# Pool products as three products of rounded parts, and the means ahead of the last gate unit

### Which function is being tuned?

```python
for g, w in enumerate((2, 4, 8, 16)):
    s = cs[:, P + 1:P + 1 + L, sl] - cs[:, P + 1 - w:P + 1 - w + L, sl]   # sum of the last w rows of u
    outs.append(s / cnt[None, :, None])                                   # cnt = min(pos + 1, w)
d = (concat(outs) - u).reshape(B, L, 4, 128)
z = einsum('blgc,gcd->blgd', d, w_pool)                                   # float32
o_pool = z * pool_scale
mixed = concat([o_attn * silu(g_attn), o_pool * silu(g_pool)])
y = mixed @ w_out
x = LN(alpha * x + gate * y) * ln_g + ln_b
```

### What does the change do?

The means and the pool weights are each split in a rounded high part and the rest, and a `z` unit is three products of these parts, accumulated in one bank. ScalarE makes the high parts (`mean_high`, just before the tanh of one gate unit of the group), VectorE the low parts (`mean_low`, just behind that unit's evacuation). `pool_mean` comes before the evacuation of the group's last gate unit, where it came behind it; for the last group it stays at gate unit 0, now behind `last_keys`. The residual gates get two buffers; the load of the sample rows waits for the last unit.

```diff
+MEAN_AT = {g: unit_index("gp", g, NCH - 1 if g != GROUPS[3] else 0) for g in GROUPS}
...
-    gateB = place("gateB", [P, 2, D], at=r_u)
+    gateP = place("gateP", [P, D], at=r_u)
+    gateS = place("gateS", [P, D], at=r_u + UB * 4)
+    dA = place("dA", [P, TOK], F32R, at=r_u + UB * 4)
+    dB = place("dB", [P, TOK], F32R, at=r_u + 2 * UB * 4)
...
+    def mean_buffers(g):
+        return (sB, dA, dB) if g % 2 == 0 else (sA, dB, dA)
...  SyncE
-            for s in range(NSEQ):
-                sp.dma_start(gateB[LS * s:LS * (s + 1), 1, :], g_rows[1 + s:2 + s, :].to_broadcast([LS, D])).then_inc(ld_gate, 16)
             sp.wait_ge(unit_done, LAST_PROJ + 1)
             sp.dma_start(lnG[:], ln_g.to_broadcast([P, D])).then_inc(ld_ln, 16)
             sp.dma_start(lnB[:], ln_b.to_broadcast([P, D])).then_inc(ld_ln, 16)
+            sp.wait_ge(unit_done, NU)
+            for s in range(NSEQ):
+                sp.dma_start(gateS[LS * s:LS * (s + 1), :], g_rows[1 + s:2 + s, :].to_broadcast([LS, D])).then_inc(ld_gate_s, 16)
...  TensorE
                 if kind == "z":
-                    pe.wait_ge(d_done, GROUPS.index(j) + 1)
-                    mm = pe.matmul(bank[:, 0:CW], wp[:, j, :], dd[:, cols(c)], start=True, stop=True)
+                    pe.wait_ge(dhi_done, GROUPS.index(j) + 1)
+                    pe.wait_ge(dlo_done, GROUPS.index(j) + 1)
+                    _, hi, lo = mean_buffers(j)
+                    pe.matmul(bank[:, 0:CW], wp_hi[:, j, :], hi[:, cols(c)], start=True, stop=False)
+                    pe.matmul(bank[:, 0:CW], wp_hi[:, j, :], lo[:, cols(c)], start=False, stop=False)
+                    mm = pe.matmul(bank[:, 0:CW], wp_lo[:, j, :], hi[:, cols(c)], start=False, stop=True)
...  ScalarE
+            def mean_high(g):
+                full, hi, _ = mean_buffers(g)
+                act.wait_ge(d_done, GROUPS.index(g) + 1)
+                act.activation(hi[:], full[:, 0:TOK], ACT.Copy).then_inc(dhi_done, 1)
...
+                if UNITS[n][0] == "gp" and MEAN_AT[UNITS[n][1]] == n:
+                    mean_high(UNITS[n][1])
                 evac_unit(n)
...  VectorE
+            def mean_low(g):
+                full, hi, lo = mean_buffers(g)
+                dve.wait_ge(dhi_done, GROUPS.index(g) + 1)
+                dve.tensor_tensor(lo[:], full[:, 0:TOK], hi[:].bitcast(F32), ALU.subtract).then_inc(dlo_done, 1)
...
                 kind, j, c = UNITS[n]
-                if UNITS[n] == ("gp", GROUPS[3], 0):
-                    pool_mean(j)
                 if n in TRANSPOSED_IN:
                     last_keys(2 * TRANSPOSED_IN[n])
                     last_keys(2 * TRANSPOSED_IN[n] + 1)
+                if kind == "gp" and MEAN_AT[j] == n:
+                    pool_mean(j)
                 if not any(n in units for units in WITHIN.values()):
                     evac_unit(n)
-                if kind == "gp" and c == NCH - 1 and j != GROUPS[3]:
-                    pool_mean(j)
+                if kind == "gp" and MEAN_AT[j] == n:
+                    mean_low(j)
```

More of the change, by code:

```diff
@@ L280, in hybrid_step @@
     sB = place("sB", [P, UW], at=r_u + 2 * UB * 4)
-    gateB = place("gateB", [P, 2, D], at=r_u)
+    gateP = place("gateP", [P, D], at=r_u)
+    gateS = place("gateS", [P, D], at=r_u + UB * 4)
+    assert D <= UB
+    dA = place("dA", [P, TOK], F32R, at=r_u + UB * 4)
+    dB = place("dB", [P, TOK], F32R, at=r_u + 2 * UB * 4)
+    assert TOK <= UB
     w_raw = place("w_raw", [P, RAW, KT, P])
@@ L306, in hybrid_step @@
     PT3b = place("PT3b", [P, 256], at=r_part + 768 * 4)
+    r_wp = top[0]
     wp = place("wp", [P, 4, P])
+    wp_lo = place("wp_lo", [P, 4, P], F32R, at=r_wp)
     vnew = place("vnew", [P, NSEQ, P])
@@ L312, in hybrid_step @@
     ident, sel, bT, psc, skp, sks = (consts[:, a:b] for a, b in CONST_PARTS)
[L313 to L316, removed]
+    r_front = region(4 * P * 4)
+    wp_hi = place("wp_hi", [P, 4, P], F32R, at=r_front)
+    cpad = place("cpad", [P, KT, 32], at=r_front)
+    thc = place("thc", [P, KT, 9], at=r_front + KT * 32 * 4)
+    shT = place("shT", [P, KT, 9], at=r_front + KT * 41 * 4)
+    s1T = place("s1T", [P, KT, 9], at=r_front + KT * 50 * 4)
+    assert KT * 59 <= 4 * P
     psc2 = place("psc2", [P, 4])
@@ L346, in hybrid_step @@
     sem = nc.alloc_semaphore
-    ld_c = sem("ld_c"); ld_small = sem("ld_small"); ld_cs = sem("ld_cs"); st_parts = sem("st_parts"); ld_parts = sem("ld_parts"); gate_sum = sem("gate_sum"); st_rows = sem("st_rows"); ld_gate = sem("ld_gate")
+    ld_c = sem("ld_c"); ld_small = sem("ld_small"); ld_cs = sem("ld_cs"); st_parts = sem("st_parts"); ld_parts = sem("ld_parts"); gate_sum = sem("gate_sum"); st_rows = sem("st_rows"); ld_gate = sem("ld_gate"); ld_gate_s = sem("ld_gate_s")
     ld_ada = [[sem(f"ld_ada{i}_{h}") for h in range(2)] for i in range(4)]
@@ L375, in hybrid_step @@
     yb_done = sem("yb_done")
+    wphi_done = sem("wphi_done"); wplo_done = sem("wplo_done"); dhi_done = sem("dhi_done"); dlo_done = sem("dlo_done")
     def keys_sets(i):
         return (PT1, PT2, PT3) if i % 2 == 0 else (PT1b, PT2b, PT3b)
+    def mean_buffers(g):
+        return (sB, dA, dB) if g % 2 == 0 else (sA, dB, dA)
     def cols(c):
@@ L534, in _ @@
             sp.wait_ge(st_rows, 16)
-            sp.dma_start(gateB[:, 0, :], g_rows[0:1, :].to_broadcast([P, D])).then_inc(ld_gate, 16)
-            for s in range(NSEQ):
-                sp.dma_start(gateB[LS * s:LS * (s + 1), 1, :], g_rows[1 + s:2 + s, :].to_broadcast([LS, D])).then_inc(ld_gate, 16)
+            sp.dma_start(gateP[:], g_rows[0:1, :].to_broadcast([P, D])).then_inc(ld_gate, 16)
             sp.wait_ge(unit_done, LAST_PROJ + 1)
@@ L707, in unit @@
                 if kind == "z":
-                    pe.wait_ge(d_done, GROUPS.index(j) + 1)
-                    pe.wait_ge(ld_small, 16)
-                    dd = sB if j % 2 == 0 else sA
-                    mm = pe.matmul(bank[:, 0:CW], wp[:, j, :], dd[:, cols(c)], start=True, stop=True)
+                    pe.wait_ge(wphi_done, 1)
+                    pe.wait_ge(wplo_done, 1)
+                    pe.wait_ge(dhi_done, GROUPS.index(j) + 1)
[4 more added lines that the diff above has]
+                    mm = pe.matmul(bank[:, 0:CW], wp_lo[:, j, :], hi[:, cols(c)], start=False, stop=True)
                 else:
@@ L1106, in _ @@
                     evac_ada(after[n])
+                if after.get(n) == 5:
+                    act.wait_ge(ld_small, 16)
+                    act.activation(wp_hi[:], wp[:], ACT.Copy).then_inc(wphi_done, 1)
                 if UNITS[n] == ("z", GROUPS[3], 0):
@@ L1393, in _ @@
                     link(dve.tensor_scalar(nss[:], sks[:], -1.0, None, ALU.mult))
+                if n == 12:
+                    dve.wait_ge(wphi_done, 1)
+                    dve.tensor_tensor(wp_lo[:], wp[:], wp_hi[:].bitcast(F32), ALU.subtract).then_inc(wplo_done, 1)
                 kind, j, c = UNITS[n]
-                if UNITS[n] == ("gp", GROUPS[3], 0):
-                    pool_mean(j)
                 if n in TRANSPOSED_IN:
@@ L1413, in _ @@
                     last_keys(NSTEP - 1)
-                row = 0 if t < TILES - 1 else 1
+                gate = gateP if t < TILES - 1 else gateS
                 w = slice(w0, w0 + n)
@@ L1418, in _ @@
                 if m == 0:
-                    dve.wait_ge(ld_gate, 16 * GROWS)
+                    dve.wait_ge(ld_gate, 16)
                     dve.wait_ge(whi_done, NBLK + KT)
+                if t == TILES - 1 and w0 == 0:
+                    dve.wait_ge(ld_gate_s, 16 * NSEQ)
                 if t >= 2 and w0 == 0:
                     dve.wait_ge(st_y[t % 2], 16 * (t // 2))
-                dve.tensor_tensor(r, proj_ps[:, (NU + m) % 3, 0:n], gateB[:, row, w], ALU.mult).then_inc(g_done, 1)
+                dve.tensor_tensor(r, proj_ps[:, (NU + m) % 3, 0:n], gate[:, w], ALU.mult).then_inc(g_done, 1)
                 dve.wait_ge(g_done, m + 1)
```

### Where does the old version spend its time?

One profiled execution on the slowest core, in us unless ns is written; L12 is line 12 of the kernel. 1 busy time (PEld: TensorE's weight loads), 2 busy tenths in 40 slices (PEclk: granted clock), 3 DMA queues, 4 the chain that ended last, 5 costly groups with the idle time before them and its releaser, 6 DMA issues.

```text
span 434.0 us, 6742 instructions
## 1 busy us (share of the span) xinstructions
PE 419.0 (97%) x2616; PEld 368.9 (85%) x2616; DVE 269.1 (62%) x535; ACT 128.3 (30%) x314; POOL 129.8 (30%) x103
## 2 busy tenths in 40 slices
PE   7799999999999999999999999999999999999993
PEld 3477888989999999898999998999978888888883
DVE  6655683411127667737666465685594988888875
ACT  3747632111210002434245162362481000000000
POOL 1268642202223210284241322521004333333300
PEclk9899999999999999999999999999999999999998
DMA  8999600608211311202100120102582122222231
GB/s 286 424 416 409 258 2 0 243 0 284 99 50 42 108 48 50 54 8 51 22 35 8 48 56 8 49 2 56 107 286 98 56 98 91 86 82 83 89 146 48
DMA packets 22824, 47.59 MB, mean 110 GB/s; under 512 B 11205, under 2 KB 13637, under 8 KB 21481
## 3 DMA queue, kind: packets, MB, share of 16 engines
q1 hardware_dynamic: 22792, 47.16, 31.4%
HBM read 41.71 MB, written 6.36 MB: 111 GB/s over the span
## 4 chain that ended last, share of the span: by engine, by line
PE 88%; DVE 4%; DMA 2%; ACT 2%; issue 1%; SPq 1%; POOL 1%; DVEq 0%; POOLq 0%; ACTq 0%
PE proj_ps L721 15%; PE proj_ps L723 15%; PE proj_ps L722 15%; PE proj_ps L855 8%; PE proj_ps L856 8%; PE proj_ps L857 8%; PE s_ps L585 3%; PE s_ps L761 3%; DMA wada<-w_ada 2%; PE s_ps L784 2%; PE proj_ps L711 2%; PE proj_ps L679 1%; PE proj_ps L666 1%; DVE wo_lo L1349 1%; PE proj_ps L667 1%
## 5 line engine op out<-in xcount | busy, mean ns | idle before, releaser
L721 PE MATMUL proj_ps<-h_hi,w_hi 128*128 128x384 f32 x384 | 133.7, 348 | 0.0
L723 PE MATMUL proj_ps<-h_hi,w_lo 128*128 128x384 f32 x384 | 129.3, 337 | 0.0
L722 PE MATMUL proj_ps<-h_lo,w_hi 128*128 128x384 f32 x384 | 129.3, 337 | 0.0
L1468 POOL TENSOR_TENSOR w_lo<-w_raw,w_hi 128x1024 fp32r<-128x1024 f32 x16 | 41.1, 2570 | 139.6 <-ACT w_hi L994 139.5
L721 PEld LDWEIGHTS proj_ps<-h_hi,w_hi 128*128 128x128 f32 x384 | 72.4, 189 | 2.9 <-issue 1.1
L722 PEld LDWEIGHTS proj_ps<-h_lo,w_hi 128*128 128x128 f32 x384 | 72.5, 189 | 0.8
L723 PEld LDWEIGHTS proj_ps<-h_hi,w_lo 128*128 128x128 f32 x384 | 72.4, 188 | 0.0
L855 PE MATMUL proj_ps<-wo_hi,m_hi 128*128 128x512 f32 (+1 forms) x152 | 58.8, 387 | 0.8 <-DVE mixed L1242 0.8
L856 PE MATMUL proj_ps<-wo_lo,m_hi 128*128 128x512 f32 (+1 forms) x152 | 58.5, 385 | 0.0
L857 PE MATMUL proj_ps<-wo_hi,m_lo 128*128 128x512 f32 (+1 forms) x152 | 58.4, 384 | 0.0
L1237 DVE SCALAR_TENSOR_TENSOR mixed<-th,proj_ps 128x384 f32<-128x384 f32 x24 | 13.3, 553 | 53.7 <-ACT th L1008 53.7
(11 more groups left out here) (193 smaller groups left out, 603.2 us busy)
## 6 DMA issues: line engine op xcount, KB each, us to landing
w_raw<-w_in SPq DMA_DIRECT2D x18, 512.0 KB, 5.4
wada<-w_ada SPq DMA_DIRECT2D x8, 1024.0 KB, 19.1
xs<-x_all SPq DMA_DIRECT2D x9, 512.0 KB, 8.4
xf<-x_all SPq DMA_DIRECT2D x9, 512.0 KB, 4.0
wada_late<-w_ada SPq DMA_DIRECT2D x2, 2048.0 KB, 8.0
y_out<-yr SPq DMA_DIRECT2D x8, 512.0 KB, 2.9
wo_raw<-w_out SPq DMA_DIRECT2D x4, 512.0 KB, 3.4
wo_rest<-w_out SPq DMA_DIRECT2D x4, 512.0 KB, 8.7
```

Source lines behind the costliest of these rows:

```text
L721: pe.matmul(bank[:, 0:CW], w_hi[:, w, k, :], hi, start=(k == 0), stop=False)
L722: pe.matmul(bank[:, 0:CW], w_hi[:, w, k, :], lo, start=False, stop=False)
L723: mm = pe.matmul(bank[:, 0:CW], w_lo[:, w, k, :], hi, start=False, stop=(k == KT - 1))
L1468: pool.tensor_tensor(w_lo[:, b % 2], w_raw[:, b % RAW], w_hi[:, b % 2].bitcast(F32), ALU.subtract).then_inc(wlo_done, 1)
```

### How fast was the old version?

| | |
|---|---|
| time, median of 3 runs | 435.41 us (435.06 to 436.1) |
| span of the profiled execution | 434.0 us |
| TensorE matmuls busy | 419.0 us, 97% |
| VectorE busy | 269.1 us, 62% |
| ScalarE busy | 128.3 us, 30% |
| GpSimd busy | 129.8 us, 30% |
| chain that ended last | PE 88%, DVE 4%, DMA 2%, ACT 2% |
| ScalarE, high parts of a weight block, 128x1024 (L994) | 1061 ns each |
| ScalarE, tanh of a gate unit, 128x384 (L1008) | 494 ns each |
| from 205 to 330 us: TensorE, VectorE busy | 124.1 and 82.1 of 125 us |
| granted TensorE clock from 205 to 330 us | 1.00 of full |

### What was expected?

TensorE was taken to bound the kernel nearly everywhere, but VectorE where the last pool group ends. Delay 3.2 us less 2.0 gained, plus up to 0.8 in the group before: 1.2 to 2.0 slower, 436.9 us, range 434.5 to 438.8.

### What happened to the run time?

The kernel now needs 1.1% more time.

The changed kernel takes 439.82 us (median of 5 runs, 439.24 to 440.91) against 435.11 us before (434.3 to 436.1). The ratio is 1.0113, with a 95% interval of 1.0100 to 1.0126: 4.7 us slower. The profiled execution spans 437.5 us, where the one of before spanned 434.0.

What follows compares the result with a forecast made beforehand.

Steps and rivals of the forecast that it cites:

- What bounds the place: At the last pool group, VectorE without a gap until 322.88 us releases the first output product; its delay delays all that follows.
- The delay on that chain: Last group, mean behind key copies: mean 1.7, high parts 1.2, tanh 0.45, evacuation 0.55, low parts 1.35; 3.2 us later.
- The gain on TensorE: Pool units: three rounded products 0.52 us against 0.745 plain; 0.22 saved each, 2.7 for twelve, 2.0 before the last mean.
- The wait at the third group: In the group before the last, the same chain probably ends up to 0.8 us after its first pool unit could run.
- The sum: Whole kernel: 3.2 us delay less 2.0 gained, plus up to 0.8 at the group before; 1.2 to 2.0 us slower.
- The way to the other side: Last group: steps overlap better, VectorE's chain slips only 1.35 us, 2.7 us saved win; 434.1 us (faster by over 0.2%: 0.15).

### Why the prediction had the direction right and the size wrong

The prediction was 436.9 us, 1.8 us slower, within 434.5 to 438.8; measured were 439.82 us, 4.7 us slower.

**The main cause of the 4.7 us** lies at the last pool group and where the output begins. With the last group alone put back (plain products, no splits, its mean ahead of the key copies) the kernel took 435.12 us, as before the change. Two costs make it up: VectorE's chain reaches the output 2.8 us later, and TensorE's clock is at its lower level for 3.4 us behind the wait, which costs 1.5 us more.

**What bounds the place: right.** The prediction said that VectorE, not TensorE, sets the start of the output. With only the last mean moved ahead of VectorE's key copies (copies out of PSUM that it makes for attention), 1.8 us left VectorE's chain, the output started 1.8 us earlier and the kernel took 436.89 us.

**The delay on that chain: near.** Laid out step by step (mean, high parts, tanh, evacuation, low parts) it came to 3.2 us; it is 2.85 us in the trace. The mean behind the copies and the splits make it together. With the order changed and nothing split the kernel took 434.72 us, since the mean then fits into VectorE's wait for ScalarE's tanh ahead of the gate evacuation.

**The gain on TensorE: mis-sized, about twice too large.** The prediction took 0.22 us for each unit, from a piece of the chain of waits with two plain products in 1.49 us. That piece holds a start-up gap beside the products: two plain products that follow the matmul ahead without one end 1.29 us behind it. Issuing nine of them twice cost 6.09 us, 0.68 each; issuing nine units of three rounded products twice cost 5.23 us, 0.58 each. The gain is 0.10 us for a unit by these times and 0.12 by the ends of the matmuls in the traces, so 0.9 to 1.1 us instead of 2.0 ahead of the last group. The Trainium skill ("FP8 and Floating Point Precision", TensorE Precision Notes) says that true FP32 takes four passes through the array; 0.68 us beside 0.17 us for one product of rounded parts agrees. An estimate from these four passes against three products gives a gain of a quarter of the plain price, 0.17 us at most, and not 0.22.

**The wait at the third group: right, a little short.** The prediction named up to 0.8 us for which TensorE would wait for the third group's low parts; it is 1.04 us and eats the gain of nine units. With the low parts ahead of the gate evacuation and the last group plain the wait fell to 0.20 us and the kernel took 434.13 us.

**The clock: missing altogether, and with it 1.5 us.** The prediction moved the start of the output as if the products behind it kept their pace. The idle stretch grew from 0.78 to 3.36 us, and the granted clock was 0.52 over the next 3.4 us, with a product every 0.43 us instead of every 0.23. Six idle matmuls in the stretch took 1.8 us off the changed kernel (437.98 us) though the output started no earlier. With none of the change in the kernel, two needless subtractions on VectorE that lengthened the stretch to 3.31 us brought the same slow products (438.83 us). The Trainium skill ("TensorE: Matmul & The Clock Gate", The HAM clock gate) says that the gate sets a half or a full rate by how busy TensorE has lately been; the trace agrees.

**The sum, set right.** 2.85 us of chain, less 0.9 to 1.1 us of gain, plus 1.04 us of wait is 2.8 to 3.0 us; the trace shows 2.8. With 1.5 us of slow clock it is 4.3 to 4.5 us, against 4.7 measured. The first three terms alone, as first sized, gave 1.2 to 2.0 us.

**The way to the other side: half came.** It needed VectorE's chain to slip by only the 1.35 us of low parts, and 2.7 us of gain. With the last mean ahead of the key copies and the low parts ahead of the evacuation, the chain slipped by 0.7 us in the one profiled execution, and the output began 0.2 us earlier than before. But the gain that counts is 0.9 to 1.1 us: a unit became cheaper by about half of what was thought, and the three of the last group end before VectorE does and only lengthen TensorE's wait. The kernel took 436.01 us, 434.80 in its fastest execution. Its slower ones have a lower mean granted clock, so the clock seems to have taken the rest; no trace shows it.

### What carries over to other kernels?

Where a second engine's chain sets the start of a long TensorE stage, price a delay twice: the delay itself, and what the clock costs when TensorE's wait grows, as here from 0.78 us to 2.73 us and more. Idle matmuls in the wait are a guard, and a test; they must end before the wait does, or they delay what follows. Trade plain fp32 products for three rounded ones only where the splits fall into idle time of the splitting engines (here the first three groups, 434.13 us), and leave the one group plain whose operands are made on the chain. Take the price of a product from the distance between the ends of matmuls that follow each other, or issue it twice, and not from a piece of the chain that begins with a gap.

### What did the runs show of the hardware?

- How long TensorE may idle before the clock falls was not one sharp length in these runs. In the profiled executions it held behind 0.78, 1.88, 2.05 and 2.20 us of idle time and fell behind 2.73, 3.31 and 3.36. With 2.05 us the six times of one kernel stood in two bunches, 436.2 and 438.0 to 439.3.
- A fall cost much the same each time, 1.3 to 1.6 us. From the first output product to the end of the span it took 110.8 to 110.9 us in the eleven profiled executions in which the clock held there, and 112.2, 112.3 and 112.4 us in the three in which it fell. Among the eleven is one in which a VectorE subtraction for the output weights took 3.4 us instead of 1.2 (110.9 us), so that hold-up cost the output nothing there.
- A GpSimd subtraction of 2.68 us held up a VectorE subtraction beside it (2.48 us instead of 1.22). In the changed kernel one low part of the output weights took 3.41 us beside a GpSimd subtraction of 2.96 us. In the kernel before, the same pair went the other way: VectorE kept its 1.21 us each and GpSimd's took 4.64 us. The Trainium skill ("SBUF — State Buffer", SBUF: two separate sides) calls the pair of ports that the two share a lock that whoever starts first holds for the whole instruction. The first two cases agree: each held-up subtraction ends 1.08 us behind GpSimd's. The third is not told by that alone: two VectorE subtractions that began behind GpSimd's (325.59 and 326.72 us against 325.56) still ran ahead of it at full pace, and no run shows what decides that.
